# Retention stage: chunks of 256 tokens, sample states in four packed tiles, sample work spread over the prompt steps

## What was changed

A step still covers 512 prompt tokens, now as two chunks of 256: `kv_state(0)`, `o_chunk(0)`, `kv_state(1)`, `o_chunk(1)`. The host packs the sample states into 32 tiles of 512 KB (two states of one head for each). Four tiles form a ring made of buffers freed elsewhere; they are loaded and stored by SyncE's queue and updated in place. Each of the 16 steps (four per head) now also handles two tiles, that is four samples: cast, eight output matmuls, and eight update matmuls in two parts. Sample projections (`samp_a`, `samp_b`) run in the first step of a head. The retention norm gain moves from a GpSimd multiplication into the copies of `tail` and `samp_d`. `project_branch` becomes a generator, so its last four items in the memory branch and its first two in the retention branch lie between retention's instructions. The temporary tiles `tf` go from eight to four in the memory branch's projection and from six to four in retention.

```diff
-    sret = din("sret", [NB, 4, 256, 256]); sconv = din("sconv", [NB * 2, D])
+    sret = din("sret", [32, 128, 1024]); sconv = din("sconv", [NB * 2, D])
...
+        def project_items(bidx, first, hook=None):
...
+                        yield fc, g
...
-        project_branch(2, False)
-        tf_n[0] = NTF + 2
+        tf_n[0] = NTF
+        B_pr = [[B_gaux], B_x[1], B_stg, B_hb]
+        pr = [gaux[:], xbuf[1][:], stgt[:], hbt[:].bitcast(F32)]
+        pr_next = [0]
+
+        def s_load(upto):
+            while pr_next[0] < min(upto, 32):
+                n = pr_next[0]
+                pr_next[0] += 1
+                P.op('sp', lambda e, n=n: e.dma_start(out=pr[n % 4], in_=sret[n]), writes=B_pr[n % 4], dma_sem='ss%d' % (n % 4))
+
+        projM = project_items(2, False)
+        pull(projM, 10)
+        s_load(4)
+        pull(projM, 26)
+
+        _v, BL_S32 = arF.view(0, 512); S32 = _v
...
+        foS = [None]
+
+        def samp_a(h):
+            P.tag = 'ret_s'
+            WA, BWA, WB, BWB = ret_w(h)
+            P.op('sp', lambda e: e.dma_start(out=maskSf, in_=c_maskSf[h]), writes=BL_maskSf, dma_sem='hc3')
+            proj_rot(h, 0, slice(LP, NT), 128, csS, BL_csS, qS[:, 0:128], qS[:, 128:256], BL_qS)
+            proj_rot(h, 256, slice(LP, NT), 128, csS, BL_csS, kS[:, 0:128], kS[:, 128:256], BL_kS)
+            fv = falloc()
+            for (o_, w0) in ((0, 0), (256, 256)):
+                for k in range(8):
+                    mm(psf[fv][:, o_:o_ + 256], hT[:, k, LP:NT], WB[:, k, w0:w0 + 256], k == 0, k == 7, [B_hT, BWB], B_psf[fv])
...
+        def samp_b(h):
+            P.tag = 'ret_s'
+            hi = halloc()
+            for dch in range(2):
+                tr(psh[hi][:, dch * 128:(dch + 1) * 128], kS[:, dch * 128:(dch + 1) * 128], idb[:], BL_kS, B_psh[hi])
...
+        def s_cast(h, s_):
+            for pp in range(2):
+                n = (h * 4 + s_) * 2 + pp
+                P.op('act', lambda e, pp=pp, n=n: e.copy(out=Sqf[:, pp * 1024:(pp + 1) * 1024], in_=pr[n % 4]),
+                     reads=B_pr[n % 4], writes=BL_Sqb[pp * 4:(pp + 1) * 4])
+
+        def s_out(h, s_):
+            P.tag = 'ret_s'
+            if s_ == 0:
+                foS[0] = falloc()
+                mm(psf[foS[0]][:, 0:256], stmS, vtmS, True, True, [BL_stmS, BL_vtmS], B_psf[foS[0]])
+            f = foS[0]
+            for dch in range(2):
+                for j in range(4):
+                    P.op('pe', lambda e, dch=dch, j=j: e.matmul(
+                        psf[f][32 * j:32 * j + 32, 0:256], lhsT=qms[:, dch * 512 + (4 * j + s_) * 32:dch * 512 + (4 * j + s_) * 32 + 32],
+                        rhs=Sqb[:, j, dch, :], start=False, stop=True, skip_group_check=True),
+                        reads=[B_mx, BL_Sqb], writes=[B_psf[f]])
+
+        def s_upd(h, s_, pp):
+            P.tag = 'ret_s'
+            n = (h * 4 + s_) * 2 + pp
+            fk = [falloc(), falloc()]
+            for dch in range(2):
+                for jj in range(2):
+                    j = pp * 2 + jj
+                    mm(psf[fk[jj]][:, dch * 256:dch * 256 + 256], kdm[32 * j:32 * j + 32, s_, dch * 128:(dch + 1) * 128],
+                       vtmS[32 * j:32 * j + 32, :], True, True, [BL_kdm, BL_vtmS], B_psf[fk[jj]])
+            for jj in range(2):
+                v = pr[n % 4][:, jj * 512:(jj + 1) * 512]
+                P.op('dve', lambda e, v=v, f=fk[jj]: e.scalar_tensor_tensor(
+                    out=v, in0=v, scalar=CDS[h], in1=psf[f][:], op0=ALU.mult, op1=ALU.add),
+                    reads=[B_psf[fk[jj]], B_pr[n % 4]], writes=[B_pr[n % 4]])
+                ffree(fk[jj])
+            P.op('sp', lambda e: e.dma_start(out=nrs[n], in_=pr[n % 4]), reads=B_pr[n % 4], dma_sem='o_nrs%d' % (n % 4), is_out=True)
+
...
+        load_cs(0)
+        tables(0)
+        P.tag = 'ret'
+        qi = prot(0, 0)
+        samp_a(0)
+        pull(projM, 99)
+        load_cs(1)
+        projR = None
+        for i in range(16):
+            h, g = i // 4, i % 4
+            WA, BWA, WB, BWB = ret_w(h)
+            P.tag = 'ret'
+            s_cast(h, g)
+            ki = prot(i, 256)
...
+            if g == 0 and h > 0:
+                samp_a(h)
+                P.tag = 'ret'
...
+            for cc in range(2):
+                fs = falloc()
+                t0 = cc * 256
+                for dch in range(2):
+                    mm(psf[fs][:, 0:256], th_[ki][:, dch * 512 + t0:dch * 512 + t0 + 128],
+                       th_[qi][:, dch * 512 + t0:dch * 512 + t0 + 256], dch == 0, dch == 1, [B_th[ki], B_th[qi]], B_psf[fs])
+                for dch in range(2):
+                    mm(psf[fs][:, 256:384], th_[ki][:, dch * 512 + t0 + 128:dch * 512 + t0 + 256],
+                       th_[qi][:, dch * 512 + t0 + 128:dch * 512 + t0 + 256], dch == 0, dch == 1, [B_th[ki], B_th[qi]], B_psf[fs])
+                for (o_, nn) in ((0, 256), (256, 128)):
+                    P.op('dve', lambda e, fs=fs, sx=sx, cc=cc, o_=o_, nn=nn: e.tensor_tensor(
+                        out=stmX[sx][:, cc * 384 + o_:cc * 384 + o_ + nn], in0=psf[fs][:, o_:o_ + nn], in1=maskX[:, 0:nn], op=ALU.mult),
+                        reads=[B_psf[fs], B_mq], writes=B_stmX[sx])
+                ffree(fs)
+            s_load((h * 4 + g) * 2 + 4)
+            s_out(h, g)
+            s_upd(h, g, 0)
+            if i < 15:
+                if i + 2 < 16:
+                    load_cs(i + 2)
+                P.tag = 'ret'
+                qn = prot(i + 1, 0)
+            else:
+                projR = project_items(0, False)
+                pull(projR, 1)
+            if g == 3 and h < 3:
+                tables(h + 1)
+            if i > 0:
+                P.tag = 'ret'
+                tail(i - 1)
+            s_upd(h, g, 1)
+            P.tag = 'ret'
+            fo = [None, None]
+
...
+            def kv_state(cc, h=h, g=g):
+                n = g * 2 + cc
+                fkv = falloc()
+                for dch in range(2):
+                    for jb in range(2):
+                        c = cc * 2 + jb
+                        mm(psf[fkv][:, dch * 256:dch * 256 + 256], kdt1[:, c, dch * 128:(dch + 1) * 128], vtm1[:, c, :],
+                           jb == 0, jb == 1, [BL_kdt, B_vtm1], B_psf[fkv])
+                if n > 0:
+                    P.op('dve', lambda e: e.scalar_tensor_tensor(out=S32, in0=S32, scalar=CDX[h], in1=psf[fkv][:], op0=ALU.mult, op1=ALU.add),
+                         reads=[B_psf[fkv], BL_S32], writes=[BL_S32])
...
+                if n < 7:
+                    P.op('act', lambda e: e.copy(out=Sbf[(n + 1) % 2].rearrange("p c e -> p (c e)"), in_=S32),
+                         reads=[BL_S32], writes=[B_Sbf[(n + 1) % 2]])
...
+            kv_state(0)
+            o_chunk(0)
+            kv_state(1)
+            if i == 15:
+                pull(projR, 1)
+            o_chunk(1)
+            ov = [psf[fo[c // 2]][:, (c % 2) * 256:(c % 2) * 256 + 256] for c in range(4)]
+            rs_, Brs = rms_rows(ov, [B_psf[fo[c // 2]] for c in range(4)], 4, [onb1[:, c, :] for c in range(4)], B_onb1)
+            for c in range(4):
+                P.op('dve', lambda e, c=c, rs_=rs_, ov=ov: e.scalar_tensor_tensor(
+                    out=onb1[:, c, :], in0=ov[c], scalar=rs_[:, c:c + 1], in1=gsg1[:, c, :],
+                    op0=ALU.mult, op1=ALU.mult), reads=[B_psf[fo[c // 2]], Brs, B_gsg1], writes=B_onb1)
+            ffree(fo[0]); ffree(fo[1])
+            if g == 3:
+                samp_c(h)
+            if i < 15:
+                qi = qn
```

More of the change, by code:

```diff
@@ L22 @@
 EPS = 1e-6
+RC2 = 256
 GROUPS = [(0, 512), (512, 512), (1024, 512), (1536, 512), (2048, 128)]
@@ L190, in _consts @@
     lg64 = lg.astype(np.float64)
-    r = np.arange(512, dtype=np.float64)
+    r = np.arange(RC2, dtype=np.float64)
     j = np.arange(128, dtype=np.float64)
@@ L195, in _consts @@
     qdecX = np.exp(lg64[:, None] * (r[None, :] + 1.0))
-    kdecX = np.zeros((128, 16))
+    kdecX = np.zeros((128, 8))
     for h in range(4):
-        for c in range(4):
-            kdecX[:, h * 4 + c] = np.exp(lg64[h] * (511.0 - (c * 128 + j))) / 16.0
-    cdX = np.exp(lg64 * 512.0)
+        for c in range(2):
+            kdecX[:, h * 2 + c] = np.exp(lg64[h] * (RC2 - 1.0 - (c * 128 + j))) / 16.0
+    cdX = np.exp(lg64 * RC2)
     t = np.arange(128)
@@ L205, in _consts @@
     maskSf = np.where(same[None] & (d8[None] >= 0), np.exp(lg64[:, None, None] * np.maximum(d8, 0.0)[None]), 0.0) / 16.0
-    rmd = np.zeros((128, 64))
+    rmd = np.zeros((128, 16))
     for h in range(4):
-        for b in range(NB):
-            sel = bb == b
-            rmd[sel, h * NB + b] = np.exp(lg64[h] * (7.0 - tt[sel])) / 16.0
+        for rr in range(4):
+            sel = (bb % 4) == rr
+            rmd[sel, h * 4 + rr] = np.exp(lg64[h] * (7.0 - tt[sel])) / 16.0
     qdS = np.exp(lg64[:, None] * (np.arange(LS, dtype=np.float64)[None, :] + 1.0))
@@ L333, in build_nc @@
         AH_N = 8192
```

(175 more changed lines are left out.)

373 lines of the change are left out of this document (80 added, 293 removed).

## What the kernel has to compute

```python
def retention(q, k, v, state0):          # 4 heads, DK = DV = 256
    def step(S, blk):
        qc, kc, vc = blk
        s = jnp.einsum('bihd,bjhd->bhij', qc, kc) * inner[None]
        o = (jnp.einsum('bhij,bjhe->bihe', s, vc)
             + jnp.einsum('bihd,bhde->bihe', qc, S) * q_dec[None, :, :, None])
        S = (S * chunk_dec[None, :, None, None]
             + jnp.einsum('bjhd,bjhe->bhde', kc * k_dec[None, :, :, None], vc))
        return S, o
    S, o = lax.scan(step, state0, (to_chunks(q), to_chunks(k), to_chunks(v)))

# prompt: state0 = 0, 2048 tokens; samples: state0 = state_ret (128, 4, 256, 256), 8 tokens each
# new states of both are outputs; rotary on q, k before; per-head RMS norm, gain, silu gate behind
```

## Where the time went without the edit

| | before |
|---|---|
| median of 3 runs | 1516.25 us (1514.04 to 1517.47) |
| profiled execution: time / span of slowest core | 1512.97 us / 1511.3 us |
| PE (TensorE) busy | 1238.3 us, 82% |
| VectorE / ScalarE / GpSimd busy | 598.2 / 471.9 / 402.1 us |
| retention stage, first projection to last sample pass | about 799 to 1310 us of the span |
| mean granted TensorE clock, slowest core | 0.929 |

### Its profile

The page is one execution under the profiler, slowest core; times in us unless marked ns, Lnnn a source line. Parts: engine busy times, 40 slices in busy tenths (PEclk is TensorE's granted clock), DMA queues, the critical chain, the costliest instruction groups (busy, mean ns, idle before and its releaser), DMA issues.

```text
span 1511.3 us, 24086 instructions; the slowest of 8 cores (1490.3 to 1511.3 us)
## 1 busy us (share of the span) xinstructions
PE 1238.3 (82%) x7809; PEld 689.2 (46%) x7930; DVE 598.2 (40%) x1057; ACT 471.9 (31%) x996; POOL 402.1 (27%) x474
## 2 busy tenths in 40 slices
PE   1799988999999788769999946974993895699984
PEld 1444444445544444434446633651662564244431
DVE  2644433432223454451224443453444445211255
ACT  3622222222223333331223333332342333322232
POOL 0022211220000000003335543542653364233200
PEclk9999999999999999989999977995995897799998
DMA  6741111134546647551212047028207503711264
GB/s 184 182 73 29 29 29 28 29 54 74 100 84 111 101 83 118 106 96 45 44 29 45 30 145 185 19 64 233 62 19 203 127 19 100 214 29 29 76 225 159
DMA packets 51978, 136.47 MB, mean 90 GB/s; under 512 B 5644, under 2 KB 25804, under 8 KB 46992
## 3 DMA queue, kind: packets, MB, share of 16 engines
q0 software_dynamic: 15200, 73.41, 25.4%
q1 hardware_dynamic: 36656, 61.52, 12.7%
HBM read 162.55 MB, written 28.98 MB: 127 GB/s over the span
## 4 chain that ended last, share of the span: by engine, by line
PE 59%; DVE 11%; DMA 10%; issue 8%; ACT 7%; POOL 4%; DVEq 1%; ACTq 0%; SPq 0%; POOLq 0%
PE psf L430 57%; DMA arF<-sret 5%; DMA arH<-cmv 3%; PE psh L433 2%; ACT th L869 1%; DMA arF<-xp 1%; DVE arH L1191 1%; DVE ssb L865 1%; DVE hb L1159 1%; POOL th L973 1%; POOL th L980 1%; DVE th L876 1%; DVE arF L1295 1%; ACT arH L1301 1%; DVE arH L1234 1%
## 5 line engine op out<-in xcount | busy, mean ns | idle before, releaser
L430 PE MATMUL psf<-hT,w 128*128 128x512 bf16 (+1 forms) x3462 | 687.3, 352 | 4.8 <-issue 0.8
L430 PEld LDWEIGHTS psf<-hT,w 128*128 128x128 bf16 x3520 | 321.2, 99 | 331.8 <-issue 19.1
L430 PE MATMUL psf<-ob,w 128*128 128x512 bf16 (+1 forms) x927 | 195.2, 349 | 2.0 <-DVE arH L1234 0.2
L430 PEld LDWEIGHTS psf<-ob,w 128*128 128x128 bf16 x960 | 87.6, 99 | 93.1 <-issue 3.5
L430 PE MATMUL psf<-w,hT 128*128 128x256 bf16 x1088 | 126.7, 277 | 0.0
L430 PEld LDWEIGHTS psf<-w,hT 128*128 128x128 bf16 x1088 | 108.0, 100 | 16.9
L430 PE MATMUL psf<-th,arH 128*128 128x8 bf16 x256 | 16.3, 170 | 90.3 <-ACT arH L1215 90.1
L505 ACT ACTIVATE tf<-psf,hbg 128x512 f32<-128x512 f32 (+1 forms) x63 | 40.4, 641 | 151.0 <-PE psf L430 151.0
L410 POOL DMA_DIRECT2D w<-wb x38 | 21.4, 565 | 221.2 <-PE psf L430 172.8
L520 POOL TENSOR_TENSOR mgd<-tf,mgd 128x512 bf16<-128x512 f32 (+1 forms) x47 | 47.4, 1013 | 109.2 <-DVE tf L516 109.2
L516 DVE SCALAR_TENSOR_TENSOR tf<-tf,psf 128x512 f32<-128x512 f32 (+1 forms) x47 | 28.2, 610 | 114.1 <-ACT tf L505 89.5
(11 more groups left out here) (197 smaller groups left out, 1507.7 us busy)
## 6 DMA issues: line engine op xcount, KB each, us to landing
w<-wb POOLq DMA_DIRECT2D x38, 1024.0 KB, 10.0
arF<-sret POOLq DMA_DIRECT2D x64, 256.0 KB, 5.2
arF<-xp SPq DMA_DIRECT2D x20, 512.0 KB, 4.8
arH<-cmk POOLq DMA_DIRECT2D x16, 512.0 KB, 15.2
arH<-cmv POOLq DMA_DIRECT2D x16, 512.0 KB, 7.0
nrs<-stg SPq DMA_DIRECT2D x32, 256.0 KB, 3.7
nrs<-arH SPq DMA_DIRECT2D x32, 256.0 KB, 5.9
xbuf<-xp SPq DMA_DIRECT2D x12, 512.0 KB, 5.5
```

What stands on the lines that cost most here:

```text
L430: P.op('pe', lambda e: e.matmul(out, lhsT=lhsT, rhs=rhs, start=start, stop=stop), reads=reads, writes=[wbuf])
```

## A guess before measuring

Retention was taken as bound by PE in steps and the sample loop between; 82 - 3.5 + 7 + 5 + 9 = 99.5 us a head, times four 110 us less, 1406 us, with earlier first loads 1402 us, range 1368 to 1438.

## Timing with the edit

Run time went up by 1.2%.

The changed kernel took 1532.61 us (median of 10 runs) against 1513.38 us of the kernel before: a ratio of 1.0123 (95% interval 1.0105 to 1.0141), 1.2% slower. The forecast had been 1402 us. Three lines of the page after: the span, the PE's busy tenths and the granted clock in 40 slices of about 38 us each.

What follows compares the result with a forecast made beforehand.

Steps and rivals of the forecast that it cites:

- The kernel is bound in retention by the PE in the steps and by the sample loop between them: Retention, about 511 us: PE busy 70.5 of 75 us in prompt steps; load, cast, update, store loop bounds the 52 us between.
- The sample transfers have a whole step to run in: Retention: the change spreads the sample loop over the prompt steps, so its transfers have a whole step to run in.
- The sum, 99.5 us a head: A retention head: 82 - 3.5 + 7 + 5 + 9 = 99.5 us, 27.5 less than the 127 us before.
- the wait for the state inside a step: Second chunk needs the first's state, a VectorE pass and a cast: 2.2 us a step, 9 us a head allowed.
- The 16 sample matmuls of a step: Samples put back 16 matmuls of 256 columns in each retention step: 1.8 us a step, 7 us a head.
- Its 0.9 us for eight ordinary matmuls: Shorter chunks save eight 256-column matmuls a step, about 0.9 us at the 1.04 us eight take in a row; 3.5 us a head.
- Its 5 us a head for the samples' projections and transposes: Sample projections and transposes, now at full clock, add about 5 us to a retention head.
- The strongest way to end slower: Ring loads wait for landed stores each step, clock 0.61 throughout retention: near 1560 us; chance of any slower result 0.04.

## Review

### Why the prediction was wrong

The main cause of the slowdown is a set of ties in the kernel's own bookkeeping that no data asks for: the diff's `B_pr` tracks the fourth tile of the ring by the whole list `B_hb`, to which an earlier stage, outside the diff, had appended four pieces of an on-chip tensor that the stages share; in retention these are the places of the bf16 prompt state, the cast sample states and the masked scores. In the changed kernel the PE (TensorE) waited 85.7 us for the prompt-state cast, 70.8 us of it in the 8 steps in which that cast stood until a sample store had landed, and 38.3 us for a sample load that its matmuls did not need. With the tile tracked by its own two buffers and nothing else changed, the kernel took 1409 us (0.9314 of the kernel before) instead of 1532 us, so the ties cost 123 us and turned a gain of 104 us into a loss of 19. Part of the 123 us is the clock: in one head the ties added 30 us of idle PE and 6 us of PE busy time, at a granted clock of 0.84 instead of 0.97.

- **The kernel is bound in retention by the PE in the steps and by the sample loop between them: right.** Without the ties the samples cost no stretch of their own, and a head takes 101 us where it had taken 127.
- **The sample transfers have a whole step to run in: the step that failed.** They do have the time, but the forecast put at nothing what other work waits for them, and it says nothing of what `B_hb` holds by then. In place of a free step, the state cast waited for a store in 8 of the 16 steps, and the sample matmuls for a load in 7 of them. With only the prompt state tied to the tile, the waits for its cast were back at 86 us and the kernel took 1480 us; with the cast sample states and the masked scores tied, the wait for the load was back at 38.6 us and the kernel took 1472 us; either of these two last alone cost at most 6 us.
- **The sum, 99.5 us a head, had the right size, with terms that erred both ways.** Without the ties two heads took 101.0 and 101.4 us. Of its terms, the wait for the state inside a step had been put at 2.2 us a step and showed as 27.2 us in 15 waits, 1.8 us each. A wait for the rotary passes, 18.0 us in 21 times, was not in the sum. The 16 sample matmuls of a step had been priced at 1.8 us as ordinary ones; they took about 1.0 us (0.34 us for eight narrow outputs and 0.32 us for each of the two groups of four updates, start to start). Its 0.9 us for eight ordinary matmuls fits a run of 64 (7.15 us), not the 1.04 us that it named beside it. Its 5 us a head for the samples' projections and transposes was not measured apart.
- **The strongest way to end slower** that the forecast named was a ring that waits for its own stores in each step, with the clock at 0.61 throughout, at 1560 us. That the time came out near that is luck. A store was being waited for, but by another instruction and for another reason: without the ties the same ring on the same queue costs the PE no named wait. The clock fell less than supposed, to 0.84 and 0.83 in two heads and not to 0.61; it was 0.50, the lower of its two levels (1.2 of 2.4 GHz), in the 19 us around one long stop (906 to 925 us), of which the PE was busy 3.15 us.
- **SyncE's queue made the stops longer, but is not the cause.** Letting the sine table's load go without waiting for the cosine table's moved the cast's wait from 85.7 to 74.1 us and the time from 1532 to 1525 us. With the tile's own two buffers the queue was unchanged, a store at a head's end left 20.8 us after the cosine load, and the PE waited only 1.8 us for the cast there.

The Trainium skill's page "DMA: Bandwidth & Descriptors", section "Anatomy of one DMA — SWDGE (gpsimd) path", says of DMA engines that they do not wait on semaphores themselves; the issuing sequencer does, before dispatch. This case's trace of the changed kernel agrees for SyncE's queue: the sine table's load, which waits for the cosine table's, left 12.95 us after it (914.77 against 901.82 us), and everything behind it, the store among it, left later still. The Trainium skill's page "Perfetto Trace Analysis", section "Optimization Strategy", advises to find the gaps on the engine and the semaphore behind them, and says that it may help to check the dataflow in the source. Here that was the way: the releaser of an 18.97 us stop of the prompt-state cast was a store of other data, and the source showed no flow between the two.

What stays open: the remaining 27.2 us of state waits and 18.0 us of rotary waits were not worked on, and the effect of 256-token chunks by themselves was not run apart. That the cosine load is slow at a head's end because of the weights issued just ahead of it is read from their order and was not tested.

### What to carry to other kernels

When a buffer is reused under a framework that derives waits from names, the cost of the reuse is in the whole list of things that name now covers; look up what has been appended to it before you count on overlap. When a trace shows an instruction released by a transfer of data that it never touches, suspect the bookkeeping first, and test it with a kernel that changes only the names. Price such ties in pairs as well: two that cost at most 6 us each alone formed a chain that cost 62 us together.

### What the runs showed of the hardware

Narrow matmuls overlap. In the kernel whose fourth tile was tracked by its own two buffers, in a step at full clock (1.00 from 888 to 893 us), the eight sample output matmuls (128 x 32 weights, 256 columns, four different column groups) and the four updates (32 rows, two row groups) stand so in the timeline:

```profile
...
888.47 0.40 PE L1076 MATMUL psf<-arH,qms 128*32 128x256 bf16 x8
888.81 0.39 PE L430 MATMUL psf<-arF 32*128 32x256 bf16 x4
889.13 3.63 PE L430 MATMUL psf<-hT,w 128*128 128x512 bf16 x16
...
```

Eight start 0.34 us ahead of the next instruction, and four 0.32 us. Six other steps of the first two heads show 0.33 to 0.34 us and 0.32 to 0.33 us. In the kernel before, a run of 64 ordinary 128 x 128 matmuls of 256 columns took 7.15 us, which is 0.89 us for eight and 0.45 us for four. The Trainium skill's page "TensorEngine Tiling (Array Packing)", sections "The Solution" and "Theoretical Speedup", describes such narrow tiles as independent and gives a theoretical speedup of up to four times for a dimension of 32 or less. This trace agrees in direction, with 0.89 / 0.34 = 2.6 times for the outputs and 0.45 / 0.32 = 1.4 times for the updates, which used two row groups at a time.
